# First-layer tokens transposed unscaled, with the RMS factor applied at VectorE's evictions

**Profile.** How to read it: one execution, slowest core, us unless ns; L and a number is a source line. 1 busy time by engine, 2 the same in 40 slices (tenths; PEclk the granted TensorE clock), 3 DMA queues, 4 the chain that set the end, 5 groups by cost and what they waited for, 6 DMA issues and landing times.

```text
span 1777.6 us, 25814 instructions
## 1 busy us (share of the span) xinstructions
PE 1747.0 (98%) x9175; PEld 1482.3 (83%) x9175; DVE 1411.9 (79%) x1583; ACT 1159.8 (65%) x1416; POOL 87.7 (5%) x137
## 2 busy tenths in 40 slices
PE   7999999999999999999999999999999999999998
PEld 7988888898888888888888888888888798878886
DVE  8864454697898998999989999999999887656555
ACT  5644444464777777778777777777777656544554
POOL 0000000001800000000001000000000001000000
PEclk9999999998999999999999999999999999999999
DMA  9555555544899999999999999989999834335520
GB/s 336 165 182 190 188 189 189 168 164 150 325 376 364 395 371 357 373 378 380 376 350 396 395 366 365 378 317 373 384 348 388 292 119 159 127 122 165 164 95 36
DMA packets 211858, 486.92 MB, mean 274 GB/s; under 512 B 13413, under 2 KB 14644, under 8 KB 211780
## 3 DMA queue, kind: packets, MB, share of 16 engines
q1 hardware_dynamic: 209984, 480.02, 75.4%
q0 software_dynamic: 1152, 4.19, 0.6%
q10 hardware_dynamic: 644, 1.63, 0.2%
HBM read 482.67 MB, written 3.15 MB: 273 GB/s over the span
## 4 chain that ended last, share of the span: by engine, by line
PE 92%; DVE 5%; ACT 1%; issue 1%; DMA 0%; ACTq 0%; POOL 0%; POOLq 0%; DVEq 0%
PE ps L1846 84%; DVE wlo L1062 2%; PE ps L2137 1%; DVE arena L1520 1%; PE ps L2099 1%; PE ps L2100 1%; DVE arena L1053 1%; ACT whi L536 0%; PE ps L2289 0%; PE ps L1990 0%; PE ps L2303 0%; PE ps L1938 0%; PE ps L2033 0%; PE ps L2346 0%; PE ps L2070 0%
## 5 line engine op out<-in xcount | busy, mean ns | idle before, releaser
L1062 DVE TENSOR_TENSOR wlo<-raw,whi 128x1024 fp32r<-128x1024 f32 x910 | 1070.4, 1221 | 243.9 <-ACT whi L536 243.3
L536 ACT ACTIVATE whi<-raw 128x1024 fp32r<-128x1024 f32 x910 | 913.0, 1053 | 450.2 <-PE ps L1846 448.4
L1846 PE MATMUL ps<-whi,ya 128*128 128x512 f32 x2272 | 727.4, 393 | 2.6 <-DVE ya L1053 1.4
L1846 PEld LDWEIGHTS ps<-whi,ya 128*128 128x128 f32 x2272 | 426.8, 188 | 91.3 <-issue 2.1
L1846 PE MATMUL ps<-wlo,ya 128*128 128x512 f32 x1136 | 442.9, 390 | 0.0
L1846 PE MATMUL ps<-whi,yh 128*128 128x512 f32 x896 | 285.8, 390 | 0.0
L1846 PEld LDWEIGHTS ps<-wlo,ya 128*128 128x128 f32 x1136 | 213.7, 188 | 42.4
L1846 PEld LDWEIGHTS ps<-whi,yh 128*128 128x128 f32 x896 | 168.2, 188 | 35.6 <-issue 0.6
L1846 PE MATMUL ps<-hhi,whi 128*128 128x256 f32 x656 | 188.3, 287 | 2.7 <-DVE hlo L1124 2.2
L1846 PE MATMUL ps<-hlo,whi 128*128 128x256 f32 x656 | 185.8, 283 | 0.0
L1846 PE MATMUL ps<-hhi,wlo 128*128 128x256 f32 x656 | 185.8, 283 | 0.0
(11 more groups left out here) (366 smaller groups left out, 1166.4 us busy)
## 6 DMA issues: line engine op xcount, KB each, us to landing
raw<-in_moe_w_gate SPq DMA_DIRECT2D x112, 1024.0 KB, 7.2
raw<-in_moe_w_up SPq DMA_DIRECT2D x112, 1024.0 KB, 7.4
raw<-in_moe_w_down SPq DMA_DIRECT2D x112, 1024.0 KB, 7.2
raw<-in_even_w_in SPq DMA_DIRECT2D x21, 1024.0 KB, 5.2
raw<-in_w_in SPq DMA_DIRECT2D x20, 1024.0 KB, 5.9
raw<-in_odd_w_in SPq DMA_DIRECT2D x16, 1024.0 KB, 5.6
raw<-in_ffn_w_gate SPq DMA_DIRECT2D x14, 1024.0 KB, 5.1
raw<-in_ffn_w_up SPq DMA_DIRECT2D x14, 1024.0 KB, 5.2
```

The lines of the kernel that those rows point to most:

```text
L536: act.activation(hi_of(u)[:, n], raw[:, c % RAW, n], ACT.Copy).then_inc(w_hi, 1)
L1062: dve.tensor_tensor(lo_of(u)[:, n], raw[:, c % RAW, n], hi_of(u)[:, n].bitcast(F32), ALU.subtract).then_inc(w_lo, 1)
L1846: ins = pe.matmul(o, s, m, start=first and n == 0, stop=last and n == 2, skip_group_check=True)
```

**Starting point.**

| what | value |
|---|---|
| time, median of 3 runs | 1778.37 us (1778.29 to 1779.61) |
| the profiled execution's own time | 1779.35 us |
| its span in the profile | 1777.6 us |
| TensorE busy | 1747.0 us (98%) |
| VectorE busy | 1411.9 us (79%) |
| ScalarE busy | 1159.8 us (65%) |
| chain that ended last: TensorE's share | 92% |
| granted TensorE clock, mean | 0.995 |

**Task.**

```python
def hybrid_mixer(h, w_in, conv_w, lru_conv_w, lru_conv_b, wa, ba, wx, bx, lam, w_out):
    p = h @ w_in
    c_gate, b_gate, v, u, g = jnp.split(...)
    y_a = b_gate * causal_depthwise_conv(c_gate * v, conv_w)
    uc = causal_depthwise_conv(u, lru_conv_w) + lru_conv_b
    y_b = rg_lru(uc, wa, ba, wx, bx, lam) * jax.nn.gelu(g)
    return jnp.concatenate([y_a, y_b], axis=-1) @ w_out

def first_block(x, ...):
    for l in range(2):
        h = rms_norm(x, norm_mix[l])
        x = x + hybrid_mixer(h, ...)
        h = rms_norm(x, norm_ffn[l])
        x = x + (swiglu(h, ...) if l == 0 else moe_swiglu(h, ...))
    return rms_norm(x, norm_final)
```

**Change tried.** The scaling of the tokens (`normed`) goes. TensorE transposes the raw tokens as soon as they have landed, and the parameters after them, into bank 7 instead of bank 0; ScalarE waits for the copied parameters before it evicts. TensorE spreads the factor behind the first projection in layer 0 too, and the evictions of u, g and c move from ScalarE to VectorE, which multiplies by the factor (for c, by its square; the factor that v lacks is in that square, and that of b enters at `CO`). The remaining lines renumber the spreads (`spread(2)` becomes `spread(3)`, and so on).

```diff
@@ -604,15 +604,7 @@
             def lru(l, c0):
 
                 after(c0, n=2)
-                if l == 0:
-                    used(c0 + 1)
-                    for b in range(2):
-                        ins = act.activation(UP[:, 2 * b:2 * b + 2, 3:259], ps[:, b, :].rearrange("p (c t) -> p c t", c=2), ACT.Copy)
-                    ins.then_inc(sem("lru_ev"), 1)
                 after(c0 + 2, n=2)
-                if l == 0:
-                    used(c0 + 3)
-                    act.activation(GG[:, :, :], ps[:, 2:4, :].rearrange("p b (c t) -> p (b c) t", c=2), ACT.Copy).then_inc(sem("lru_ev"), 1)
 
                 act.wait_ge(sem("lru_gate"), 2 * l + 1)
                 for c in range(4):
@@ -635,9 +627,6 @@
                     ins = act.activation(RR[:, c, :], RR[:, c, :], ACT.Exp, scale=s8[:, 4 * l + c:4 * l + c + 1])
                 ins.then_inc(sem("lru_a"), 1)
                 after(c0 + 5)
-                if l == 0:
-                    used(c0 + 5)
-                    act.activation(CO[:, :, :], ps[:, 0:2, :].rearrange("p b (c t) -> p (b c) t", c=2), ACT.Copy).then_inc(sem("lru_ev"), 1)
                 after(c0 + 6)
                 act.wait_ge(sem("lru_m"), l + 1)
                 act.activation(TT[:, :, :], TT[:, :, :], ACT.Sqrt, scale=-1.0).then_inc(sem("lru_s"), 1)
@@ -653,6 +642,7 @@
                 after(c0 + 10, n=3)
 
 
+            act.wait_ge(s_ptc, 1)
             turn(0, gcol(0, C_NMIX), hhi)
             for u in range(1, SPL):
                 split((u, 0))
@@ -1086,12 +1076,6 @@
                     dve.wait_ge(s_x, 16)
                 dve.tensor_tensor_reduce(junk, src, src, 1.0, 0.0, ALU.mult, ALU.add, ssq[:, 1:2]).then_inc(sem("ssq_v"), 1)
 
-            def normed(k, src):
-
-                dve.wait_ge(sem("rstd"), k + 1)
-                for i in range(NT):
-                    dve.tensor_scalar(HTOK[:, i, :], src[:, i, :], rst[:, i:i + 1], None, ALU.mult).then_inc(sem("h_ready"), 1)
-
             def turn(k, gain, hi, lo):
 
                 b = TB[k]
@@ -1156,10 +1140,9 @@
                 dve.memset(UP[:, :, 0:3], 0.0)
                 link(dve.memset(CV[:, :, 0:2], 0.0))
                 after(c0, n=2)
-                if l == 1:
-                    used(c0 + 1)
-                    spread(1)
-                    tt(UP[:, :, 3:259], bank2(4), rbc, ALU.mult).then_inc(sem("lru_ev"), 1)
+                used(c0 + 1)
+                spread(l + 1)
+                tt(UP[:, :, 3:259], bank2(4 * l), rbc, ALU.mult).then_inc(sem("lru_ev"), 1)
                 dve.wait_ge(sem("lru_ev"), 3 * l + 1)
                 w = C_LCONV + 16 * l
                 for c in range(4):
@@ -1173,9 +1156,8 @@
                 ins.then_inc(sem("lru_uc"), 1)
                 dve.wait_ge(sem("lru_uc"), l + 1)
                 after(c0 + 2, n=2)
-                if l == 1:
-                    used(c0 + 3)
-                    tt(GG, bank2(2), rbc, ALU.mult).then_inc(sem("lru_ev"), 1)
+                used(c0 + 3)
+                tt(GG, bank2(2), rbc, ALU.mult).then_inc(sem("lru_ev"), 1)
                 dve.wait_ge(sem("lru_ev"), 3 * l + 2)
                 link(tt(GT, GG, GG, ALU.mult))
                 link(dve.tensor_scalar(GT, GT, 0.044715, 1.0, ALU.mult, ALU.add))
@@ -1190,10 +1172,9 @@
 
                 dve.scalar_tensor_tensor(TT, GT, 1.0, TT, ALU.add, ALU.mult).then_inc(sem("lru_m"), 1)
                 after(c0 + 5, n=2)
-                if l == 1:
-                    used(c0 + 5)
-                    link(tt(R2, RB[:, :], RB[:, :], ALU.mult))
-                    tt(CO, bank2(0), R2.unsqueeze(1).to_broadcast([P, 4, S]), ALU.mult).then_inc(sem("lru_ev"), 1)
+                used(c0 + 5)
+                link(tt(R2, RB[:, :], RB[:, :], ALU.mult))
+                tt(CO, bank2(0), R2.unsqueeze(1).to_broadcast([P, 4, S]), ALU.mult).then_inc(sem("lru_ev"), 1)
                 dve.wait_ge(sem("lru_s"), l + 1)
                 link(tt(TT, TT, II, ALU.mult))
                 for c in range(4):
@@ -1221,8 +1202,7 @@
                     for c in range(4):
                         ins = dve.scalar_tensor_tensor(CO[:, c, :], CV[:, c, k:k + S], col(0, w + 4 * k + c), CO[:, c, :], ALU.mult, ALU.add)
                     link(ins)
-                if l == 1:
-                    link(tt(CO, CO, rbc, ALU.mult))
+                link(tt(CO, CO, rbc, ALU.mult))
                 after(c0 + 8)
                 used(c0 + 9)
                 tt(YF[:, 0:4, :], CO, bank2(0), ALU.mult).then_inc(sem("lru_y"), 1)
@@ -1237,10 +1217,9 @@
                 after(c0 + 11, n=2)
 
             ssq_of(0, X[:, 1, :], HTOK[:, 1, :])
-            normed(0, X)
 
             dve.wait_ge(s_pt, 1)
-            dve.tensor_copy(PT[:, 0, 0:R0], ps[:, 0, 0:R0]).then_inc(s_ptc, 1)
+            dve.tensor_copy(PT[:, 0, 0:R0], ps[:, 7, 0:R0]).then_inc(s_ptc, 1)
             dve.wait_ge(s_ptc, 1)
             LAM = PT[:, 0, C_LAM:C_LAM + 8]
             dve.scalar_tensor_tensor(sm[:, 72:80], LAM, -1.0, LAM, ALU.mult, ALU.max).then_inc(sem("abs_made"), 1)
@@ -1526,7 +1505,7 @@
             CVV = ar(2592, 10, S)
             after(c, dn, 2)
             used(c + 1, dn)
-            spread(2)
+            spread(3)
             tt(XP[:, 0:4, 3:259], bank2(4), rbc, ALU.mult).then_inc(sem("x_ev"), 1)
             dve.tensor_tensor(r12q, r12, r12, ALU.mult)
             dve.wait_ge(sem("x_ev"), 1)
@@ -1753,7 +1732,7 @@
                    ALU.subtract).then_inc(sem("a_lo"), 1)
 
             after(c, dn, 2)
-            spread(3)
+            spread(4)
             after(c + 2, dn)
             scaled(1, MK[:, 0:4, :], "k_ev")
             att_max(0)
@@ -1851,8 +1830,8 @@
 
             def spread(k):
 
-                pe.wait_ge(sem("rstd"), (3, 6, 9)[k])
-                r = r12 if k == 1 else rst[:, 0:NT]
+                pe.wait_ge(sem("rstd"), (1, 3, 6, 9)[k])
+                r = r12 if k == 2 else rst[:, 0:NT]
                 for i in range(NT):
                     ins = pe.matmul(ps[:, 7, P * i:P * (i + 1)], r[:, i:i + 1].to_broadcast([P, P]), ident[:, :], start=True, stop=True)
                 ins.then_inc(sem("rb"), 1)
@@ -1920,8 +1899,10 @@
 
             def turn(k, src):
 
-                hr = 2 * TURN[k] + 2
-                pe.wait_ge(sem("h_ready"), hr)
+                if k:
+                    pe.wait_ge(sem("h_ready"), 2 * TURN[k])
+                else:
+                    pe.wait_ge(s_x, 16)
                 b = TB[k]
                 for c in range(KD):
                     for i in range(NT):
@@ -1970,16 +1951,13 @@
                 pe.wait_ge(sem("t_lo"), 2 * PARTS[k] + half + 1)
 
             pe.wait_ge(s_const, 1)
-            pe.wait_ge(s_par, 16 * N_PAR)
-            pe.transpose(ps[:, 0, 0:R0], A[0:R0, 0:128], ident[0:R0, 0:R0]).then_inc(s_pt, 1)
-            pe.wait_ge(s_ptc, 1)
 
             def lru(l, c0):
                 if l == 0:
                     group_f(c0, 0, new=0)
                 else:
                     group_f(c0, 4, fresh=1)
-                    spread(0)
+                spread(l)
                 group_f(c0 + 2, 2)
                 pe.wait_ge(sem("lru_uc"), l + 1)
                 if l == 0:
@@ -2011,7 +1989,9 @@
                     else:
                         rows_t((c0 + 10 + n, 0), yh, yl, n == 0, False)
 
-            turn(0, HTOK)
+            turn(0, X)
+            pe.wait_ge(s_par, 16 * N_PAR)
+            pe.transpose(ps[:, 7, 0:R0], A[0:R0, 0:128], ident[0:R0, 0:R0]).then_inc(s_pt, 1)
             parts(0, 0)
             lru(0, U_LRU0)
 
@@ -2210,7 +2190,7 @@
             XDT = ar(0, NT, D)
             V = gbv(0, NT, D)
             group_f(c, 4, dn, fresh=2)
-            group_f(c + 2, 2, dn, mid=1)
+            group_f(c + 2, 2, dn, mid=2)
             pe.wait_ge(sem("ws_lo"), 1)
             for k in range(KD):
                 ins = three(ps[0:32, 6, 0:S], XH[:, k, :], XL[:, k, :], WSH[:, 32 * k:32 * (k + 1)], WSL[:, 32 * k:32 * (k + 1)],
```

**Forecast.** TensorE was taken to bound the kernel once its projections begin at 14.16 us. The terms summed to 0.6 us without the fall-back to half pace, 2.6 us with it; likeliest 1780.2 us, range 1778.5 to 1781.9.

**After the run.** The edit hardly moved the run time (+0.13%).

The changed kernel takes 1781.06 us (median of 21 runs, 1780.00 to 1783.26); the kernel before, in the runs beside it, 1779.23 us (21 runs, 1778.07 to 1779.75). The ratio is 1.0013, 95% interval 1.0008 to 1.0019: slower by less than the 0.2% at which the chances were split, and clear of the measurement. In microseconds the ratio is 2.3 us; the two medians lie 1.83 us apart, since the runs of each kernel fall into groups.

The account below looks back on a forecast made before the run.

Parts of the forecast that it names:

- two branches: Sum over the kernel before: 0.6 us if TensorE does not fall back to half pace before the projections, 2.6 us if it does.
- The early transposes gain nothing at the start: Program start: parameters still land at 9.17 us, split and low parts follow; parameter transpose perhaps 0.1 to 0.2 us later.
- The spread costs 0.45 us: TensorE, between the first two projections: one added spread of the factor, four matmuls, some 0.45 us.
- VectorE's added work, some 6 us, stays hidden: Three evictions, a copy, square and product added, about 6 us; 8.2 us to convolution's end fits inside TensorE's next projection.
- Half pace after the idle time costs 2 us, at even chances: TensorE idles some 4.4 us before the projections; falling to half pace there costs about 2 us, even chance.
- falls back: TensorE returning to half pace, as in the early transposes, while idle some 4.4 us between transposes and projections.

**Why the prediction was right, and which of its branches came.**

The forecast named two branches, one with and one without half pace on TensorE at the start; the one with half pace came. The main cause of the longer time, 1.90 us of the 2.52 us by which the first layer's gate matmuls begin later, is TensorE's pace at the start. The token transposes, moved forward to the tokens' landing at 6.08 us, no longer run up to the first projection; TensorE idles 4.41 us before it, and the first projection's 96 matmuls take 13.68 us. With the transposes put back behind the parameters', and all else of the change left in, TensorE idles 1.00 us, the 96 matmuls take 11.78 us and the kernel 1779.62 us, against 1781.06 us for the change and about 1779.3 us before. With 20 dummy transposes in the gap, which leave 1.25 us of idle time, they take 11.78 us too. With the early transposes alone, no spread, ScalarE's evictions and the norm's factor left out, the first two projections still take 1.56 us more than before and the kernel 1781.52 us.

Point by point:

- *The early transposes gain nothing at the start.* Right. The first projection still waits for the parameters' copy, the split of the first weight tile (2.27 us) and four low parts (1.58 us); it began at 14.33 us, before at 14.16 us. The 0.17 us are as forecast (0.1 to 0.2 us), but in the two other kernels with early transposes the same start came 0.10 and 0.27 us later than before, with the tokens landing at 5.86 and 6.03 us instead of 5.94 us, so the size of this term is not settled.
- *The spread costs 0.45 us.* Right: 0.44 us in the chain.
- *VectorE's added work, some 6 us, stays hidden.* Right for the layer that the change is in: the convolution ended at 39.70 us, and the first gate matmul started at 39.80 us, 0.12 us after the last of the projection, as without a wait. That is 0.10 us of slack, so a slower convolution would have shown. The forecast looked at that layer only: in the next one TensorE now waits for VectorE's convolution, and the stretch from the spread to the end of the gate matmuls is 0.27 us longer.
- *Half pace after the idle time costs 2 us, at even chances.* The cost came, at 1.90 us: in the changed kernel the projections begin with 256 columns every 0.213 us, and 0.120 us from 18.7 us on. The Trainium skill, page "TensorE: Matmul & The Clock Gate", section "What's actually happening", says that the array's clock is gated to 1.2 GHz by default and after idleness, and let up to 2.4 GHz by activity. The trace agrees with the lower level: 256 columns every 0.213 us are 1.2 GHz. At the upper level the matmuls stand 0.120 us apart, more than the 0.107 us of 256 columns at 2.4 GHz.
- *The time.* 1780.2 us was named as the likeliest, a value between the two branches, 0.6 us and 2.6 us, and so the time of neither. The branch with half pace came, and at the gate matmuls the sum is 0.17 + 1.90 + 0.44 = 2.51 us, which is the 2.52 us between 37.45 and 39.97 us. That the total fits the range as well is in part luck. The forecast does not say what time it adds to; on the 1778.37 us of three runs the two branches give 1778.97 and 1780.97 us. Beside the change the kernel before took 1779.23 us, and on that the half-pace branch is 1781.83 us, just inside the range (up to 1781.9 us); what was measured is less, 1781.06 us, and in the two profiled executions a later stage gives a part of the 2.5 us back.

The words "falls back" in the prediction do not fit: TensorE had no full pace to fall from. The records from which the profile makes the granted clock begin, in the changed kernel, with a rise. It stands 413.0 us before the fall that its windows show at 431.7 us (from 431.40 to 432.00 us they read 0.76), so at 18.7 us, where the matmuls close up; no record lies before it. In the kernel before, the first record is a rise too, 413.0 us before a fall at 426.35 us (from 426.20 to 426.70 us the windows read 0.65), so at 13.3 us, while the last of the 16 transposes ran. With the 20 dummy transposes in the gap the count of matmuls per microsecond (those that reach over its edges included) goes from 7 to 11 at 11.8 us, while they run; the columns are stretch, busy time and matmuls, granted clock, DMA share, GB/s:

```profile
10.80:11.80 1.00, 1.00 (x7) 1.00 1.04 285
11.80:12.80 1.00, 1.00 (x11) 1.00 1.01 393
```

So, as far as the records go, the clock did not rise and fall again: in the changed kernel TensorE went idle at 9.9 us with the clock still at the lower level, and it rose only 4.4 us into the projections. With work in the gap it rose at 11.8 us; so the idle stretch put the rise off. The kernel before had also done its transposes at half pace and then begun the projections at full pace, 0.53 us later. No row of it told what 4.4 us of idle time would do, so the even chance was a guess, and one outcome can't tell whether it was a bad one.

The two profiled executions differ by 1.5 us at the end though they differ by 2.6 us at 350 us and by 2.9 us where the router of the second layer begins. The difference is given back there, where the low pace comes again, at a place that shifts. The 32 router matmuls took 5.54 us in the profiled execution before and 3.75 us in the one after, by the chains of waits:

```profile
424.70 5.54 PE ps L2070 x32
```

```profile
427.60 3.75 PE ps L2050 x32
```

The windows of before around them, and then those of after (stretch, busy time and instructions of each engine, granted clock, DMA share, GB/s):

```profile
core 0: us, PE busy (x) PEld busy (x) DVE busy (x) ACT busy (x) POOL busy (x), PEclk, DMA share, GB/s
427.00:429.00 2.00, 2.00 (x11) 2.00 (x11) 0.00 (x0) 1.98 (x2) 0.00 (x0) 0.50 0.63 238
```

```profile
427.60:429.60 2.00, 2.00 (x18) 2.00 (x18) 1.80 (x3) 2.00 (x4) 0.83 (x2) 1.00 0.05 14
431.60:433.60 2.00, 1.07 (x7) 0.67 (x4) 1.37 (x7) 0.44 (x1) 0.00 (x0) 0.53 0.33 127
```

At the same point of the work the clock is granted at half in one execution and in full in the other: before, it fell 1.7 us after the first router matmul, and after, 4.1 us after it, when they were done. In this pair the shift is worth 1.4 us (2.9 us of difference ahead of it, 1.5 us behind), so one pair of profiles can't size an effect of this kind at the end of the span; the stretch itself can, and so can many runs. It also fits the scatter of the changed kernel's runs: the eight above 1782 us have a mean granted clock of 0.993 to 0.995, the thirteen below 1781.2 us one of 0.995 or 0.996. Where in those runs the clock was low was not traced.

**What to carry to other kernels.**

Moving work forward helps only if the whole chain behind it moves; here the parameters' landing and VectorE's split held the first projection where it was. On TensorE, work just ahead of the main stretch was worth more than the same work early: with 16 transposes that ended 1.0 us ahead of the first projection, this ran at full pace from its second matmul, and with the same transposes ended 4.4 us ahead it took 1.9 us longer. To judge such a move, read the distance between matmul starts at the head of the next long stretch, and the idle time in front of it.

**What the runs showed of the hardware that was not expected.**

The granted clock in the profile doesn't show the slow start. Windows of the changed kernel (the columns are those above):

```profile
15.00:16.00 1.00, 1.00 (x7) 1.00 (x7) 1.00 (x4) 1.00 (x2) 0.00 (x0) 1.00 1.05 389
...
19.00:20.00 1.00, 1.00 (x11) 1.00 (x10) 1.00 (x2) 0.00 (x0) 0.00 (x0) 1.00 1.05 387
```

Both read a clock of 1.00, but the first counts 7 matmuls in a microsecond and the second 11 (those that reach over its edges included). At the router the same column reads 0.50 when the pace is halved. The first record of the clock in this trace is the rise at 18.7 us, and the column reads 1.00 ahead of it as well. So at the start of a span the pace has to be read from the matmuls themselves, by the distance from one start to the next.
